# Input order, bias tables as long runs, modulation weights in later layers, and a register slice in a two-block transformer kernel

## The chip, the cores and the metric

One Trainium2 chip (trn2). The program runs on 8 cores at once. All of them compute the first block in full, each for itself; in the second block each core owns 32 of the 256 tokens. The metric is the device time in microseconds of the slowest core.

## The reference, cut to what matters

```python
def reference(x, meta_tokens, ..., final_norm_2):
    x = first_block(x, meta_tokens, rel_bias, ...)     # 256 tokens, 1024 features, 16 meta tokens in front
    return second_block(x, c_2, w_ada_2, ...)

def first_block(...):
    hn = rms_norm(h, ln_pre_mix)
    proj = hn @ w_in                                   # q, k, v of two attentions, forget logits
    o_a = swa_sink_attention(q_a, k_a, v_a, sinks, rel_bias)   # logits + tab[t5_bucket(distance)], window 128
    o_b = forgetting_attention(q_b, k_b, v_b, f_b)             # logits + cumulative log-sigmoids
    h = h + rms_norm(cat(o_a, o_b) @ w_out, ln_post_mix)
    gu = rms_norm(h, ln_pre_ffn) @ w_gate_up
    h = h + rms_norm((silu(gu[:F]) * gu[F:]) @ w_down, ln_post_ffn)     # F = 2816
    return h[:, 16:]

def second_block(x, c, w_ada, ...):
    mod = silu(c) @ w_ada + b_ada                      # 6 x 1024 values: shifts, scales, gates
    h = rmsnorm(x) * (1 + scale_a) + shift_a
    ...                                                # windowed and latent attention, gated residual
    h = rmsnorm(x) * (1 + scale_f) + shift_f
    x = x + gate_f * peer(h, w_query, sub_keys, expert_u, expert_v)     # 8 x 16 of 16384 experts per token
    return rmsnorm(x, final_norm)
```

Everything is float32. `b_w[i, j] = tab[t5_bucket(distance)]` depends on the distance alone, so a bias table of 128 x 256 is one line of values per head, read one step further for each row.

## The kernel before

**Layers and tiles.** Activations lie with their features on the partitions: `resid`, `x_high`, `x_low` are 128 x 8 chunks x tokens (272 with the meta tokens, 256 later). The weights come as 512 KB tiles of 128 output features, through a ring of 8 slots that SyncE's queue fills in order. A tile is numbered t: 13 of query and key (T_QK1), 5 of values, 8 of the output layer, 44 of the feed-forward layer, 22 of the down layer, 4 of the second block's kv (T_KV2), 8 of its queries (T_Q2), and so on. Slot t % 8 is fetched again once TensorE has used tile t - 8.

**Split products.** ScalarE writes `w_high` (the tile rounded; 4 slots, L618), VectorE writes `ring_low` (the remainder, in place of the tile, L1318), and each chunk takes three products: high x high (L938), high x low input (L939), low x high input (L940), so 24 for a tile. The down layer has the same three in L1092 to L1094. LEAD = 3: ScalarE and VectorE are three tiles ahead of TensorE. `layer` does one tile; `opening` does the first 3 (feed-forward) or 4 (kv) tiles together, chunk by chunk, since their input comes in four pairs of chunks (x_high by ScalarE, x_low by VectorE, each pair behind the norm). It waits for x_low of a pair before any product of it.

**Start.** SyncE issues tile 0, x in four quarters (L492), tiles 1 to 7 (L494). GpSimd's queue issues `rel`, the constants for the bias (one DMA of 32 rows), the condition row, and two small ones. TensorE warms up (L869), multiplies bucket table and `rel_bias` (L951, L952), and spreads the condition row over the partitions (L956); VectorE adds the mask (L1355, L1356) and copies the spread row (L1360) ahead of its first ring_low and x_low (L1366). Each engine works its instructions in this written order, so a wait holds all behind it. After tile 1 TensorE does the sum of squares (L885) and the forget logits (L967).

**Bias tables.** The bias line of 8 x 796 values goes to DRAM and comes back as five shifted tables (L527), in runs of 64 or 512 bytes; `add_bias` (L1431) adds them to the scores.

**Modulation.** `w_ada` is 48 pieces of 512 KB. GpSimd's queue fetches each into one of two slots (L531), one VectorE instruction multiplies and sums it (L1349, `modulation(n)` does the next n), and the fetch of piece j waits until piece j - 2 is used:

```python
def fetch_modulation(j):
    pool.wait_ge(s["ada_used"], j - 1)
    pool.dma_start(ada_slots[:, j % 2, :], w_ada[j]).then_inc(ada_landed[j % 2], 16)
```

Where `modulation` is called in VectorE's program says when a piece is used: 10 pieces (ADA_EARLY) in the query, key and value layers, 27 in the feed-forward layer, 11 in the down layer. From piece ADA_EARLY + 2 on the fetches stand behind the second block's constants, which wait for the end of the attention.

**Norms.** `prepare_sums` (L1484 to L1491) makes products and squares of a pair of outputs for TensorE's sums; the last one stands between the last output of a layer (`lin_out`, ScalarE L711) and the next norm. The norm then gives the pairs of the next input (VectorE L1509, L1511, L1592, ScalarE x_high L757, VectorE x_low L1582).

**Own tokens.** After the kv input VectorE picks its core's 32 tokens out of 256 by eight multiplications with a mark (L1605, L1602) and the factor by two more (L1615, L1618), then makes `own_h`, the input of the own queries (L1122). The last four of their weight tiles go into the slots of the kv tiles. Twelve later tiles (`late`, L543) go to a place of their own, by GpSimd's queue.

## Time and profile before

| | us |
|---|---|
| median of 3 runs (570.48 to 571.55) | 571.07 |
| the profiled execution's own time | 564.76 |
| span of its slowest core, core 0 (others 555.8 to 561.4) | 563.0 |
| TensorE busy (share of the span) | 469.9 (83%) |
| VectorE busy | 358.9 (64%) |
| ScalarE busy | 210.6 (37%) |
| GpSimd busy | 110.3 (20%) |

The page is that of core 0. A busy share is an average over stages: in most of the span TensorE has work without a gap, at the start, at the norms and in the last quarter (expert rows by DMA) it has not. The chain that ended last says which work set the end.

### The profile page before, as it was taken

To read this page: it belongs to the slowest core of one execution; us is meant where nothing else is said; L and a number is where in the kernel's file an instruction comes from. 1 tells how busy PE (TensorE), PEld (TensorE's weight loads), DVE (VectorE), ACT (ScalarE), POOL (GpSimd) and SP (SyncE) were. 2 spreads that over 40 slices of the span, in tenths; PEclk is the share of its full clock that TensorE was granted. 3 is DMA by queue.
4 is the path that set the end of the run, shared out by engine and by line. 5 is a ranking of instruction groups with operands and counts; after the bars stand their busy time and mean duration, and the time that the engine had idled before them with its cause. 6 is when DMAs were issued, how large, how long until landed. Compare 5 with 4: busy or idle time off the path is not lost.

```text
span 563.0 us, 8342 instructions; the slowest of 8 cores (555.8 to 563.0 us)
## 1 busy us (share of the span) xinstructions
PE 469.9 (83%) x3318; PEld 372.1 (66%) x3318; DVE 358.9 (64%) x739; ACT 210.6 (37%) x392; POOL 110.3 (20%) x143
## 2 busy tenths in 40 slices
PE   5799998999989999999999999799988502835355
PEld 1479986669969999999999999594544301211112
DVE  0669768767498697877797665894413969324342
ACT  1833336976535444444454444422312201100010
POOL 2400100000000111111111000400000587776500
PEclk9599999999989999999999999989769755976768
DMA  8979974008508999899889887699314599999970
GB/s 204 314 185 300 287 231 153 1 2 265 211 1 228 322 302 305 290 315 300 294 302 291 261 266 245 196 309 299 116 53 171 177 294 323 336 321 336 309 282 19
DMA packets 37030, 132.51 MB, mean 235 GB/s; under 512 B 4392, under 2 KB 4776, under 8 KB 36832
## 3 DMA queue, kind: packets, MB, share of 16 engines
q0 software_dynamic: 18848, 69.58, 38.2%
q1 hardware_dynamic: 18000, 62.35, 34.5%
q8 instruction: 26, 0.43, 0.3%
q14 instruction: 12, 0.10, 0.1%
q10 hardware_dynamic: 144, 0.06, 0.1%
HBM read 131.81 MB, written 0.16 MB: 234 GB/s over the span
## 4 chain that ended last, share of the span: by engine, by line
PE 66%; DMA 11%; DVE 9%; POOL 6%; issue 5%; ACT 2%; another core or an unknown queue 0%; DVEq 0%; POOLq 0%; ACTq 0%
PE psum L938 11%; PE psum L940 10%; PE psum L939 10%; DMA u_rows<-up_experts,expert 4%; POOL u_rows L547 4%; PE psum L1092 4%; PE psum L1093 4%; PE psum L1094 4%; PE psum L1285 3%; DMA v_rows<-down_experts,expert 3%; PE psum L1039 2%; PE psum L1122 2%; POOL v_rows L547 2%; DMA consts<-const 2%; PE psum L1025 2%
## 5 line engine op out<-in xcount | busy, mean ns | idle before, releaser
L938 PE MATMUL psum<-x_high,w_high 128*128 128x256 f32 (+1 forms) x536 | 153.2, 286 | 3.4 <-DVE x_low L1366 3.4
L940 PE MATMUL psum<-x_high,ring_low 128*128 128x256 f32 (+1 forms) x536 | 152.4, 284 | 0.0
L939 PE MATMUL psum<-x_low,w_high 128*128 128x256 f32 (+1 forms) x536 | 152.4, 284 | 0.0
L1318 DVE TENSOR_TENSOR ring_low<-ring,w_high 128x1024 fp32r<-128x1024 f32 x96 | 117.2, 1221 | 31.8 <-ACT w_high L618 31.8
L618 ACT ACTIVATE w_high<-ring 128x1024 fp32r<-128x1024 f32 x96 | 101.1, 1055 | 61.2 <-PE psum L940 41.3
L938 PEld LDWEIGHTS psum<-x_high,w_high 128*128 128x128 f32 x536 | 102.4, 191 | 7.3 <-issue 6.6
L940 PEld LDWEIGHTS psum<-x_high,ring_low 128*128 128x128 f32 x536 | 102.5, 191 | 0.0
L939 PEld LDWEIGHTS psum<-x_low,w_high 128*128 128x128 f32 x536 | 102.0, 190 | 0.1
L1285 PE MATMUL psum<-v_rows,weighted 128*32 128x512 f32 x128 | 47.0, 812 | 60.3 <-DMA v_rows<-down_experts,expert 29.5
L1285 PEld LDWEIGHTS psum<-v_rows,weighted 128*32 128x32 f32 x128 | 11.9, 137 | 95.0 <-issue 82.8
L531 POOL DMA_DIRECT2D ada_slots<-w_ada x46 | 24.4, 530 | 253.0 <-DVE modv L1349 253.0
L1815 DVE CUSTOM_DVE_ANT_0 u_rows<-u_rows,token_x 128x1024 f32<-128x1024 f32 x32 | 39.1, 1226 | 47.1 <-DMA u_rows<-up_experts,expert 35.5
L1349 DVE CUSTOM_DVE_ANT_0 ada_slots<-ada_slots,cond 128x1024 f32<-128x1024 f32 x48 | 58.5, 1221 | 16.2 <-DMA ada_slots<-w_ada 16.2
L547 POOL DMA_INDIRECT u_rows<-up_experts,expert x32 | 34.9, 1092 | 87.7 <-DVE expert L1781 78.2
L1092 PE MATMUL psum<-ffn_high,w_high 128*128 128x256 f32 x176 | 50.6, 287 | 0.6 <-DVE silu_sb L1551 0.6
L1093 PE MATMUL psum<-ffn_low,w_high 128*128 128x256 f32 x176 | 50.0, 284 | 0.0
L1094 PE MATMUL psum<-ffn_high,ring_low 128*128 128x256 f32 x176 | 49.9, 284 | 0.0
L547 POOL DMA_INDIRECT v_rows<-down_experts,expert x32 | 34.4, 1075 | 11.7 <-issue 8.2
L1092 PEld LDWEIGHTS psum<-ffn_high,w_high 128*128 128x128 f32 x176 | 33.5, 190 | 0.8 <-DVE silu_sb L1551 0.8
L1093 PEld LDWEIGHTS psum<-ffn_low,w_high 128*128 128x128 f32 x176 | 33.7, 192 | 0.1
L853 ACT ACTIVATE pick_w<-dots 128x4 f32<-128x4 f32 x8 | 1.6, 205 | 85.6 <-DVE dots L1815 57.9
L1094 PEld LDWEIGHTS psum<-ffn_high,ring_low 128*128 128x128 f32 x176 | 33.6, 191 | 0.0
(278 smaller groups left out, 633.9 us busy)
## 6 DMA issues: line engine op xcount, KB each, us to landing
ring<-weights SPq DMA_DIRECT2D x110, 512.0 KB, 6.1
ada_slots<-w_ada POOLq DMA_DIRECT2D x48, 512.0 KB, 6.6
late<-weights POOLq DMA_DIRECT2D x12, 512.0 KB, 13.2
ring<-weights_q SPq DMA_DIRECT2D x8, 384.0 KB, 5.2
bias<-bias_line POOLq DMA_DIRECT2D x3, 512.0 KB, 8.7
small_sb<-small POOLq DMA_DIRECT2D x1, 1536.0 KB, 12.6
resid<-x_t SPq DMA_DIRECT2D x4, 272.0 KB, 10.5
consts<-const POOLq DMA_DIRECT2D x1, 860.0 KB, 6.7
```

The lines of the kernel that those rows point to most:

```text
L547: pool.indirect_dma_start(out=rows_in[:, j % slots, :], out_offset=None, in_=table, in_offset=bass.IndirectOffsetOnAxis(ap=expert[:, j:j + ...
L618: nc.scalar.activation(w_high[:, u % HIGHS, :], ring[:, u % RING, :], ACT.Copy).then_inc(s["high_set"], 1)
L938: nc.tensor.matmul(b[:, 0:n], cut_cols(high, c), xh, start=(c == 0), stop=False)
L939: nc.tensor.matmul(b[:, 0:n], cut_cols(high, c), xl, start=False, stop=False)
L940: ins = nc.tensor.matmul(b[:, 0:n], cut_cols(low, c), xh, start=False, stop=(c == DC - 1))
L1092: nc.tensor.matmul(b[:, 0:N2], high, ffn_high[:, f, :], start=(f == 0), stop=False)
L1093: nc.tensor.matmul(b[:, 0:N2], high, ffn_low[:, f, :], start=False, stop=False)
L1094: ins = nc.tensor.matmul(b[:, 0:N2], low, ffn_high[:, f, :], start=False, stop=(f == FC - 1))
L1285: ins = nc.tensor.matmul(acc_banks[half][rows, :], weighted[:, j, :], v_rows[:, j % V_SLOTS, 512 * half:512 * (half + 1)], start=(j < GROU ...
L1318: nc.vector.tensor_tensor(ring_low[:, u % RING, :], ring[:, u % RING, :], w_high[:, u % HIGHS, :].bitcast(F32), ALU.subtract).then_inc(s[" ...
L1349: nc.vector.tensor_tensor_reduce(w, w, cond[:, :], 1.0, 0.0, ALU.mult, ALU.add, modv[:, j:j + 1]).then_inc(s["ada_used"], 1)
L1815: nc.vector.tensor_tensor_reduce(row, row, token_x[:, :], 1.0, 0.0, ALU.mult, ALU.add, dots[:, j:j + 1]).then_inc(s["dots_set"], 1)
```

## The change

- SyncE issues x in two halves of four chunks each (4352 bytes in a run of one partition) in place of four quarters. The condition row is the first DMA of ScalarE's queue. The constants that GpSimd's queue loads are only the used rows of three sections.
- TensorE spreads the condition row first; the bias products come after tile 0. ScalarE copies the spread row, after x_high and w_high of tile 1. VectorE adds the bias mask after the squares.
- The bias line has 542 values a head. It is stored in three parts; three loads bring them back with long runs (one run of up to 11.7 KB a partition: all heads, shifted by one value from partition to partition), and GpSimd lays them into the five tables. VectorE waits for that before the first fox table.
- ADA_EARLY is 3. Three pieces are used in the output layer, 27 in the feed-forward layer, 15 in the down layer.
- `opening` does the products with x_high of a pair of chunks first and those with x_low after; the last bank's products of the first pair come behind those of the others.
- A register holds the first own token (read in the down layer); the own tokens and their factors are two copies of a slice at that register.

```diff
-ADA_EARLY = 10
+ADA_EARLY = 3
...
-BIAS_OWN = (0, 255, 0, -127)
-BIAS_PREV = (255, 255, P, -127)
-BIAS_META1 = (510, 143, META + P, -127)
-BIAS_META0 = (653, 143, META, -127)
-N_BIAS = 796
+BIAS_REAL = (0, 3 * P - 1, 2 * P - 1)
+BIAS_META0 = (BIAS_REAL[1], P + META - 1, P + META - 1)
+BIAS_META1 = (BIAS_META0[0] + BIAS_META0[1], META, P + META)
+N_BIAS = BIAS_META1[0] + META
...
-    put("own_block", np.broadcast_to((np.arange(CORES) == core).astype(np.float32), (P, CORES)))
+    put("own_at", np.full((P, 1), core * OWN, np.uint32).view(np.float32))
...
+        real_rows = put("real_rows", [P, HEADS, BIAS_REAL[1]], fox_at)
+        assert HEADS * BIAS_REAL[1] <= HEADS * (2 * N1 - P)
+        meta0_rows = put("meta0_rows", [P, HEADS, BIAS_META0[1]], lin_at)
+        meta1_rows = put("meta1_rows", [P, HEADS, META], lin_at + HEADS * BIAS_META0[1])
+        assert HEADS * (BIAS_META0[1] + META) <= DC * N2
...
-            for q in range(4):
-                sp.dma_start(resid[:, 2 * q:2 * q + 2, :], x_t[:, 2 * q:2 * q + 2, :]).then_inc(x_landed[q], 16)
+            for q in range(2):
+                sp.dma_start(resid[:, 4 * q:4 * q + 4, :], x_t[:, 4 * q:4 * q + 4, :]).then_inc(x_landed[q], 16)
...
-            pool.dma_start(rel_sb[0:BUCKETS, :], rel).then_inc(s["bias_in_landed"], 16)
-            pool.dma_start(consts1[0:BUCKETS, FEW_ROWS:], const1[0:BUCKETS, FEW_ROWS:]).then_inc(s["bias_in_landed"], 16)
-            pool.dma_start(cond[0:1, :], cond_row).then_inc(s["cond_landed"], 16)
             pool.dma_start(w_f_sb, w_f).then_inc(s["first_landed"], 16)
             pool.dma_start(bf_sb[0:HEADS, :], b_f).then_inc(s["first_landed"], 16)
+            pool.dma_start(rel_sb[0:BUCKETS, :], rel).then_inc(s["bias_in_landed"], 16)
+            for name, rows in (("bucket", BUCKETS), ("bmask", HEADS)):
+                at, n = CONST1[name]
+                pool.dma_start(consts1[0:rows, at:at + n], const1[0:rows, at:at + n]).then_inc(s["bias_in_landed"], 16)
+            at, n = CONST1["select"]
+            pool.dma_start(consts1[0:HEADS, at:at + n], const1[0:HEADS, at:at + n]).then_inc(s["select_landed"], 16)
             pool.wait_ge(s["bias_vec_set"], 2)
-            pool.dma_start(bias_line, bias_vec[0:HEADS, :]).then_inc(s["bias_stored"], 16)
-            for q in range(4):
-                pool.wait_ge(x_landed[q], 16)
+            bias_parts = ((BIAS_REAL, real_rows, 2 * P), (BIAS_META0, meta0_rows, META), (BIAS_META1, meta1_rows, META))
+
+            def line_of(part, pattern):
+                return bass.AP(bias_line.tensor, bias_line.offset + HEADS * part[0], pattern)
+
+            for part, rows, used in bias_parts:
+                at, n, _ = part
+                pool.dma_start(line_of(part, [[n, HEADS], [1, n]]), bias_vec[0:HEADS, at:at + n]).then_inc(s["bias_stored"], 16)
+            pool.wait_ge(s["bias_stored"], 16 * 3)
+            for part, rows, used in bias_parts:
+                n = (HEADS - 1) * part[1] + used
+                pool.dma_start(rows[:, :, :].rearrange("p h k -> p (h k)")[:, 0:n],
+                               line_of(part, [[part[1] > META, P], [1, n]])).then_inc(s["bias_tables_landed"], 16)
+
             for j in range(2):
                 pool.dma_start(ada_slots[:, j, :], w_ada[j]).then_inc(ada_landed[j], 16)
-            pool.wait_ge(s["bias_stored"], 16)
-            for table, k0, nk, at in ((bias1, 0, P, BIAS_OWN[0]), (bias1, P, P, BIAS_PREV[0]), (bias1, 2 * P, META, BIAS_META1[0]),
-                                      (bias0, 0, P, BIAS_OWN[0]), (bias0, P, META, BIAS_META0[0])):
-                shifted = bass.AP(bias_line.tensor, bias_line.offset + at, [[1, P], [N_BIAS, HEADS], [1, nk]])
-                pool.dma_start(table[:, :, k0:k0 + nk], shifted).then_inc(s["bias_tables_landed"], 16)
+
+            def lay_bias():
+
+                pool.wait_ge(s["bias_tables_landed"], 16 * 3)
+                for dst, src in ((bias1[:, :, 0:P], real_rows[:, :, P:2 * P]), (bias1[:, :, P:2 * P], real_rows[:, :, 0:P]),
+                                 (bias1[:, :, 2 * P:N1], meta1_rows[:, :, :]), (bias0[:, :, 0:P], real_rows[:, :, P:2 * P]),
+                                 (bias0[:, :, P:N1 - P], meta0_rows[:, :, 0:META])):
+                    nc.gpsimd.tensor_copy(dst, src).then_inc(s["bias_laid"], 1)
 
             def fetch_modulation(j):
                 pool.wait_ge(s["ada_used"], j - 1)
                 pool.dma_start(ada_slots[:, j % 2, :], w_ada[j]).then_inc(ada_landed[j % 2], 16)
 
+            lay_bias()
...
+            act.dma_start(cond[0:1, :], cond_row).then_inc(s["cond_landed"], 16)
...
-                act.wait_ge(x_landed[q], 16)
+                act.wait_ge(x_landed[q // 2], 16)
                 for c in (2 * q, 2 * q + 1):
                     ins = nc.scalar.activation(x_high[:, c, :], resid[:, c, :], ACT.Identity, scale=vcols("pre_mix")[:, c:c + 1])
                 ins.then_inc(s["x_high_set"], 1)
+            high_to(2)
+            act.wait_ge(s["cond_spread"], 1)
+            for half in range(2):
+                nc.scalar.activation(cond[:, 512 * half:512 * (half + 1)], bank[5 + half][:, :], ACT.Copy).then_inc(s["cond_set"], 1)
             for q in range(4):
-                if q % 2 == 0:
-                    high_to(2 + q // 2)
+                if q == 2:
+                    high_to(3)
                 square(squares[:, 2 * q:2 * q + 2, :], resid[:, 2 * q:2 * q + 2, :])
...
             def opening(banks, t0, new_input):
 
                 tiles = []
-                for c in range(DC):
-                    if c % 2 == 0:
-                        pe.wait_ge(s["x_low_set"], 4 * new_input + c // 2 + 1)
-                    xh, xl = x_high[:, c, 0:N2], x_low[:, c, 0:N2]
-                    for i, b in enumerate(banks):
-                        if c == 0:
+
+                def by_high(q, which):
+                    pe.wait_ge(s["x_high_set"], 4 * new_input + q + 1)
+                    for i in which:
+                        if q == 0:
                             tiles.append(split_tile(t0 + i))
                         high, low = tiles[i]
-                        nc.tensor.matmul(b[:, 0:N2], cut_cols(high, c), xh, start=(c == 0), stop=False)
-                        nc.tensor.matmul(b[:, 0:N2], cut_cols(high, c), xl, start=False, stop=False)
-                        ins = nc.tensor.matmul(b[:, 0:N2], cut_cols(low, c), xh, start=False, stop=(c == DC - 1))
-                        if c == DC - 1:
+                        for c in pair(q):
+                            nc.tensor.matmul(banks[i][:, 0:N2], cut_cols(high, c), x_high[:, c, 0:N2], start=(c == 0), stop=False)
+                            nc.tensor.matmul(banks[i][:, 0:N2], cut_cols(low, c), x_high[:, c, 0:N2], start=False, stop=False)
+
+                def by_low(q, which):
+                    pe.wait_ge(s["x_low_set"], 4 * new_input + q + 1)
+                    for i in which:
+                        for c in pair(q):
+                            ins = nc.tensor.matmul(banks[i][:, 0:N2], cut_cols(tiles[i][0], c), x_low[:, c, 0:N2], start=False, stop=(c == DC - 1))
+                        if q == DC // 2 - 1:
                             ins.then_inc(s["tile_used"], 1)
+
+                ready, later = range(min(len(banks), HIGHS - 1)), range(HIGHS - 1, len(banks))
+                for q in range(DC // 2):
+                    for which in ((ready, later) if q == 0 else (range(len(banks)),)):
+                        by_high(q, which)
+                        by_low(q, which)
...
-            pe.wait_ge(s["bias_in_landed"], 16 * 2)
-            hot = cst1("bucket", BUCKETS)
-            nc.tensor.matmul(bank[4][0:HEADS, 0:512], rel_sb[0:BUCKETS, :], hot[:, 0:512], start=True, stop=True)
-            nc.tensor.matmul(bank[5][0:HEADS, 0:N_BIAS - 512], rel_sb[0:BUCKETS, :], hot[:, 512:N_BIAS],
-                             start=True, stop=True).then_inc(s["bias_summed"], 1)
             pe.wait_ge(s["cond_row_set"], 1)
             for half in range(2):
-                ins = nc.tensor.matmul(bank[2 + half][:, :], ones[0:1, :], cond[0:1, 512 * half:512 * (half + 1)], start=True, stop=True)
+                ins = nc.tensor.matmul(bank[5 + half][:, :], ones[0:1, :], cond[0:1, 512 * half:512 * (half + 1)], start=True, stop=True)
             ins.then_inc(s["cond_spread"], 1)
-            pe.wait_ge(s["cond_set"], 2)
             for j in range(N_QK1):
                 linear(R_QK1 + j, T_QK1 + j, qk1_cols(j), 0 if j == 0 else None)
+                if j == 0:
+                    pe.wait_ge(s["cond_set"], 2)
+                    pe.wait_ge(s["bias_in_landed"], 16 * 3)
+                    hot = cst1("bucket", BUCKETS)
+                    nc.tensor.matmul(bank[4][0:HEADS, 0:512], rel_sb[0:BUCKETS, :], hot[:, 0:512], start=True, stop=True)
+                    nc.tensor.matmul(bank[5][0:HEADS, 0:N_BIAS - 512], rel_sb[0:BUCKETS, :], hot[:, 512:N_BIAS],
+                                     start=True, stop=True).then_inc(s["bias_summed"], 1)
...
-            dve.wait_ge(s["bias_summed"], 1)
-            m = cst1("bmask", HEADS)
-            nc.vector.tensor_tensor(bias_vec[0:HEADS, 0:512], bank[4][0:HEADS, :], m[:, 0:512], ALU.add).then_inc(s["bias_vec_set"], 1)
-            nc.vector.tensor_tensor(bias_vec[0:HEADS, 512:N_BIAS], bank[5][0:HEADS, 0:N_BIAS - 512], m[:, 512:N_BIAS],
-                                    ALU.add).then_inc(s["bias_vec_set"], 1)
-            dve.wait_ge(s["cond_spread"], 1)
-            for half in range(2):
-                nc.vector.tensor_copy(cond[:, 512 * half:512 * (half + 1)], bank[2 + half][:, :]).then_inc(s["cond_set"], 1)
...
-            modulation(2)
...
-                if next_low[0] % 2:
-                    modulation(1)
...
+            dve.wait_ge(s["bias_laid"], 5)
...
-                    dve.wait_ge(s["bias_tables_landed"], 16 * 5)
...
                 prepare_sums(q, R_OUT1)
+                if q < 3:
+                    modulation(1)
...
+            dve.wait_ge(s["second_landed"], 2 * 16)
+            own_at = nc.vector.value_load(cst2("own_at", slice(0, 1)).bitcast(U32), min_val=0, max_val=N2 - OWN)
...
-                    if next_low[0] % 2 and next_low[0] < T_KV2:
+                    if next_low[0] % 3 and next_low[0] < T_KV2:
                         modulation(1)
+                if q in (1, 2):
+                    modulation(1)
...
-            mark = cst2("own_block")
-            for b in range(CORES):
-                cols = slice(b * OWN, (b + 1) * OWN)
-                if b:
-                    settle()
-                    step(nc.vector.scalar_tensor_tensor(out=own_resid[:, :, :], in0=resid[:, :, cols], scalar=mark[:, b:b + 1],
-                                                        in1=own_resid[:, :, :], op0=ALU.mult, op1=ALU.add))
-                else:
-                    step(nc.vector.tensor_scalar(own_resid[:, :, :], resid[:, :, cols], mark[:, b:b + 1], None, ALU.mult))
+            step(nc.vector.tensor_copy(own_resid[:, :, :], resid[:, :, bass.ds(own_at, OWN)]))
...
-            step(nc.vector.tensor_tensor(own_pick[:, :, :], next_rstd.rearrange("p (b t) -> p t b", t=OWN),
-                                         mark.unsqueeze(1).broadcast_to([P, OWN, CORES]), ALU.mult))
-            settle()
-            step(nc.vector.tensor_reduce(own_rstd[:, :], own_pick[:, :, :], AX_X, ALU.add))
+            step(nc.vector.tensor_copy(own_rstd[:, :], next_rstd[:, bass.ds(own_at, OWN)]))
```

## Rows read from the trace of the kernel before

**Rows 1.** The page: the chain that ended last, by engine.
```profile
PE 66%; DMA 11%; DVE 9%; POOL 6%; issue 5%; ACT 2%; another core or an unknown queue 0%; DVEq 0%; POOLq 0%; ACTq 0%
```

**Rows 2.** That chain in order of time: start us, us, what.
```profile
2.02 11.53 DMA consts<-const
...
13.59 1.87 PE psum L951 x2
15.46 0.95 PE psum L952 x2
16.41 3.72 PE psum L956 x4
```

**Rows 3.** Windows: length, busy time and count of each engine, granted clock, DMA.
```profile
23.50:29.00 5.50, 5.45 (x25) 5.48 (x26) 5.50 (x11) 1.99 (x3) 4.42 (x5) 0.50 0.81 217
29.00:60.00 31.00, 31.00 (x237) 27.99 (x236) 23.56 (x39) 11.78 (x15) 2.69 (x5) 1.00 0.86 256
```

**Rows 4.** Timelines, end of the down layer: start, us, engine, line, [idle before].
```profile
343.83 1.06 ACT L618 ACTIVATE w_high<-ring 128x1024 fp32r<-128x1024 f32 x1 [0.63 <-PE psum L1094]
346.76 1.06 ACT L618 ACTIVATE w_high<-ring 128x1024 fp32r<-128x1024 f32 x1 [1.87 <-PE psum L1094]
...
355.77 0.47 ACT L711 ACTIVATE lin_out<-psum,vec 128x256 f32<-128x256 f32 x1
...
355.99 1.22 DVE L1349 CUSTOM_DVE_ANT_0 ada_slots<-ada_slots,cond 128x1024 f32<-128x1024 f32 x1
...
357.14 0.69 DVE L1484 TENSOR_TENSOR normed<-resid,lin_out 128x512 f32<-128x512 f32 x1
```

**Rows 5.** Timelines around the two openings, ScalarE and VectorE.
```profile
167.21 0.64 ACT L626 ACTIVATE x_high<-normed 128x512 fp32r<-128x512 f32 x1 [2.10 <-DVE normed L1308]
...
170.62 0.39 ACT L743 ACTIVATE silu_sb<-psum 128x256 f32<-128x256 f32 x1 [1.48 <-PE psum L915]
...
373.55 0.91 ACT L757 ACTIVATE x_high<-normed,modv 128x256 fp32r<-128x256 f32 x2 [2.00 <-DVE normed L1592]
...
375.68 3.61 DVE L1602 SCALAR_TENSOR_TENSOR own_resid<-resid,consts,own_resid 128x256 f32<-128x256 f32 x7
```

**Rows 6.** The chain behind the kv opening.
```profile
378.43 5.25 DMA ring<-weights_q
```

**Rows 7.** Tile resid until 24 us: issues (ns, first and last start), landings.
```profile
L492 SPq DMA_DIRECT2D resid<-x_t x4: 421/428/557, 1.2 to 2.6; - x4
...
DMA to landing us min/median/max: 8.4/10.5/11.9
```

**Rows 8.** DMA issues until 24 us: size, median us to landing.
```profile
vec<-vectors ACTq DMA_DIRECT2D x1, 54.5 KB, 5.6
...
cond<-cond_row POOLq DMA_DIRECT2D x1, 4.0 KB, 11.2
```

**Rows 9.** Timelines of the head.
```profile
13.74 1.06 ACT L592 ACTIVATE cond<-cond 1x1024 f32<-1x1024 f32 x1 [11.28 <-DMA cond<-cond_row]
...
17.07 3.39 ACT L640 ACTIVATE x_high<-resid,vec 128x272 fp32r<-128x272 f32 x8
...
22.49 3.39 DVE L1366 SCALAR_TENSOR_TENSOR x_low<-resid,vec,x_high 128x272 fp32r<-128x272 f32 x8
...
31.73 2.00 PE L885 MATMUL psum<-squares,ones 128*128 128x272 f32 x8
```

**Rows 10.** Tile bias, 20 to 100 us: landings of its five loads.
```profile
DMA to landing us min/median/max: 8.1/9.8/12.2
```

**Rows 11.** Timelines: GpSimd's memset, and VectorE's first fox table.
```profile
0.74 0.20 POOL L510 MEMSET ones<- 128x128 f32 x1 [0.29 <-POOLq L1907]
...
73.89 0.50 DVE L1449 SCALAR_TENSOR_TENSOR fox<-psum,cum_q,consts 128x272 f32<-128x272 f32 x1 [0.29 <-PE psum L975]
```

**Rows 12.** DMA issues, 288 to 345 us (down layer).
```profile
ada_slots<-w_ada POOLq DMA_DIRECT2D x9, 512.0 KB, 6.1
```

**Rows 13.** DMA issues, 162 to 288 us (feed-forward layer).
```profile
ada_slots<-w_ada POOLq DMA_DIRECT2D x26, 512.0 KB, 6.9
```

**Rows 14.** Tile late: landings of its twelve loads.
```profile
DMA to landing us min/median/max: 7.0/13.2/19.9
```

28 lines of the change are left out of this document (19 added, 9 removed).

## The prediction

> **What bounds the kernel now.** I read the chain that ended last, by engine, and then in order of time. TensorE holds 66% of it [rows 1], so an edit pays only where it moves TensorE's start, fills a gap between two TensorE stretches, or shortens a wait in one of them. Of the chain's first 24 us TensorE's real work is nothing: it waits for the bias constants until 13.59, multiplies the bias table (1.87 us and 0.95 us), spreads the condition row (3.72 us) [rows 2], and its first split product starts at 23.5 [rows 3]. From there to the end of the value layer the windows show no idle TensorE (31.00 of 31.00 us busy from 29 on) [rows 3]. VectorE does less than that (23.56 of 31 us), so ten modulations of 1.22 us taken out of there [rows 4] free an engine that sets nothing. Three other places matter: the end of the down layer, where products wait behind two modulations [rows 4]; the two openings after a norm, where TensorE waits for x_low before it does anything [rows 5]; and the second block's query weights, which can be fetched only when the kv products have freed the ring [rows 6].
>
> **The head.** Before, the order of arrival is: x quarters issued from 1.2 us, landing 8.4 to 11.9 us later, so the last at about 14.5 [rows 7]; the vectors after 5.6 us; the condition row, fourth in GpSimd's queue behind 327 KB of constants, after 11.2 us [rows 8]. ScalarE sits in front of the condition row until 13.74, and only 3.33 us later, at 17.07, starts x_high [rows 9] (Silu, table load, w_high of tile 0). After the change the condition row is the first DMA of ScalarE's queue; I give it the vectors' 5.6 us, so it is there at 6.3. The 327 KB become three short pieces (bucket 32 x 2.2 KB, mask, select), and x comes in 256 runs of 4352 bytes instead of 512 of 2176.
>
> Working it forward: Silu 6.3, x_high from 6.3 + 3.33 = 9.6, eight of them 3.39 us, end 13.0 if x is there by 9.6 (first half) and 11.3 (second half). I take that: the bytes up to x's end fall by a ninth (327 KB of 1,927 become about 120), x's packets by half. x_low has a first piece after ring_low of tile 0 and then follows at 3.39 us for four pairs [rows 9]: 10.8 to 14.2. Tile 0 then ends at 14.9 at TensorE's upper level (the last pair is 6 products of 0.12 us, a tile of 24 being 2.93 us from one w_high start to the next [rows 4]), or at 16.9 at the lower one (24 products at twice that behind 11.7). ScalarE meanwhile does w_high of tile 1 (1.06 us [rows 4]) and two copies of the condition, which VectorE did before; nearest row 0.47 for 256 columns from PSUM [rows 4], so 0.6 to 0.9 each: 15.6. These copies are now in front of TensorE's bias products, which have moved from ahead of tile 0 to behind it (1.87 + 0.95 us at the low level, 1.4 at the high). Tile 1 runs 17.0 to 19.9. The squares (four on ScalarE, two more w_high between) need until about 19.8. So the sum of squares, which began at 31.73 [rows 9], begins at about 20.1: **11.6 us earlier**. Behind it everything is the same TensorE work at the same rate.
> Bounds: if x lands no earlier than before (14.5), x_high of the last pair ends at 15.4 and tile 1, which lands behind x, is multiplied by 22.3: 9.4 us. If the condition row is there at 4.5 and x by 8, ScalarE runs 1.8 us ahead: 13.4 us. The granted clock was 0.50 from 23.5 to 29 and 1.00 after [rows 3], so the lower level cost 2.7 us before; whether the head now has it shorter is inside these bounds.
>
> **Bias tables.** The vector is finished after the squares' adds, near 21. Three stores, three loads and five GpSimd copies follow. Loads took 8.1 to 12.2 us to land [rows 10]; store and load together 18, so the copies start near 40. GpSimd's only row of this kind is a memset of 128 columns, 0.20 us [rows 11]; the three large copies have 1024 columns (1.6 us each) and the small ones 128, in all 5.2 us. Upper end four times that, 21. The bounds leave no loss on the path: VectorE now asks for them before the first fox table, which stood at 73.89 [rows 11] and moves to 62. Cost **0**, cover 17 us (1 at the upper end). Two weight fetches leave GpSimd after the loads; the next is first needed in the value layer. The loads (some 2 MB) stand beside a ring that is eight tiles ahead.
> The Trainium skill, page "SBUF — State Buffer", section "SBUF: two separate sides", says that GpSimd shares a port pair with VectorE, and that a GpSimd operation which reads SBUF and a VectorE operation with two SBUF inputs shut each other out for the whole instruction. No row of before has such a pair; the sum by that rule is the same unless VectorE's spare time is used up, which is a rival below.
>
> **Modulations.** Early ones 10 -> 3, then 3 in the output layer, 27 in the feed-forward layer as before, 15 instead of 11 in the down layer. Output layer: VectorE has gaps there, and only its last preparation of the sums is on the path: 0. Down layer, end: products started at 357.14 behind two modulations, lin_out ended at 356.24 [rows 4]. One modulation remains, so they start when lin_out is there: **0.9 us**. Down layer, pace: two slots, so one modulation per half of (landing + 1.2 use + 0.3 hand-over, an estimate). Landing had a median of 6.1 us in this layer and 6.9 in the feed-forward layer [rows 12, 13], where fetches are as dense as they will be here. So 3.8 to 4.2 us each; the new order asks for one per 4.15 us (14 from about 292.8 to 346.7). ring_low is three tiles ahead of its use, a tile is 2.93 us (two w_high starts [rows 4]), less 2.4 for w_high and ring_low: 6.4 us of cover. 13 steps of 0.1 are 1.3 us: **0**, but with little room.
>
> **Openings.** TensorE now multiplies by x_high as soon as it is there and by x_low after. Feed-forward: last x_high ended at 167.84, 12 products and then 6 at 0.12 us give 170.0; before, the first tile was free at 170.62 [rows 5]. **0.5 us**. Second block: last x_high at 374.46 [rows 5], 16 + 8 products give 377.4, first tile free at 376.8; before 378.43 [rows 6]. 1.7 us. What follows is late too: own queries wait for weights fetched into the slots just freed, 5.25 us [rows 6]. With the 0.9 above these fetches go out 2.6 us earlier, into a stretch where twelve late tiles are still landing (up to 19.9 us after issue [rows 14]). If the DMA engines are full the gain there is nearly 0, if not 2.6; I take the middle nearer to full, **1.5 us for both together**. The edit of the own tokens takes 3.61 us of slices [rows 5] off VectorE just there, replaced by two copies; it hides behind those fetches and is needed for the 1.5, but adds 0. The register load is at the start of the down layer, under the 6.4 us of cover: 0, at most 2 us of cover.
>
> **Sum.** 11.6 + 0.5 + 1.5 = 13.6 us. The profiled execution took 564.76 us (span 563.0); it should come to about 551.2. The runs' median is 571.07, 6.3 above the profile, which I carry along unchanged: 571.07 - 13.6 = 557.5 us.
>
> **Rivals.**
> (a) The down layer becomes bound by modulation fetches. The added fetches slow one another. At 8.2 us landing a modulation costs 4.85 us; 13 x 0.7 = 9.1 of lag, less 6.4 cover, and the last weights then come late too: 3 to 5 us lost, about 561.5. For it: landings up to that length; against: median 6.9 at equal density.
> (b) The other side: the same queue at its end. The gain is gone when the lag is 13.6 + 6.4 = 20 us, 1.54 us a step over 4.15, which is a landing of 9.9 us. From there on the kernel is slower than before, by 6.5 us for each further us of landing: at 10.5, 575. No median is near it.
> (c) TensorE stays at its lower level through both first tiles and x lands as before: the head gives 9.4 and less, about 560.
> (d) VectorE and GpSimd shut each other out. Copies at the upper end (21 us) against VectorE's free time in that stretch (7.4 us [rows 3], and 7 modulations of 1.22 gone) lose some 5 us: 562.5. Against it: the price of the memset, a quarter of that end. The rule of the Trainium skill quoted above speaks for it.
>
> **How the numbers follow.** Forecast 0.68; (a) 0.13; (b) 0.05; (c) 0.10; (d) 0.04. Of its own the forecast has 553 to 560: head 9.4 to 13.4, down end with own queries 0 to 2.6, FFN opening 0 to 0.6. The range takes in (a), (c) and most of (d): 552.5 to 563. A measurement of this kernel can tell 0.2% from no change. Faster 0.94, same 0.02, slower 0.04: only (b) reaches the last two.
>
> **What the profile after would show.** First split product near 11 to 12 us, sums of squares near 20, fox tables near 62 with no wait before them, products of the last pair in the down layer right behind lin_out, an idle time of VectorE for ada_slots in the down layer, but none of TensorE; first query fetch of the freed slots about 1.7 us sooner after the norm, and own products waiting longer for it. I would be wrong if TensorE waits for ring_low in the down layer, or if after the head it waits for tiles.

## The result, and the profile after

The changed kernel takes 560.71 us in the median of its five runs (four of them 559.77 to 560.82), the kernel before, run beside it, 570.48 (569.35 to 571.55). That is **9.8 us faster**, inside the range of 552.5 to 563 and 3 us above the forecast of 557.5. The ratio is 0.984, interval 0.981 to 0.987, which by itself makes 9 us (7.4 to 10.6).

How far the profiles stand for the runs: the profiled execution of after is one of its ordinary ones (560.82). That of before (564.76) was faster than any timed beside it, so these two traces differ by only 3.9 us. The traces tell in which stretch time went; for its amount I use many executions. Since in some executions, whatever the kernel, the cores of a die run at a lower clock and take longer, I use beside ratios the **core mean**: the mean span of all cores whose mean granted clock in an execution was at least 0.885, over all executions of a kernel on that chip (22 to 129 spans, standard error 0.4 to 0.9 us).

Stretches of both traces, mean over the eight cores, in us, read from the starts of the named instructions:

```
                                        before    after
start to first split product             21.4     11.5
first product to sum of squares           7.7      9.4
sum of squares to first fox table        42.2     42.2
fox table to last lin_out, output layer  77.7     77.8
output layer's end, norm, to FFN product  9.4      8.1
feed-forward layer                      128.5    130.3
down layer                               67.4     68.0
down layer's end to first kv product     10.6      8.2
kv products                              12.6     12.5
last kv to first own query product        2.7      2.1
own queries to expert lookup             52.8     55.7
lookup to end                           125.9    127.2
```

The gain is made in the first 20 us, and small amounts are won and lost at eight other places. Before, core 0 (the core of the rows ahead of the prediction) reached its first product at 23.5 us; the other seven at 19.5 to 22.5. After, the eight do so at 10.5 to 12.1. The 9.4 us of the second line hold one core apart: core 7 took 12.3, having waited twice for x_low (1.9 and 0.96 us) and stayed at the lower clock up to 22 us; the other seven took 8.5 to 9.6. In the mean over the cores the two traces differ by 5.9 us (558.9 to 553.0). The last line says nothing of the change: from lookup to end the traces of the experiments below, which have the same code there, lie 2.6 us apart.

The chain that ended last, its head, core 2 of after (start us, us, what); it answers to [rows 2]:

```profile
0.74 0.52 ACTq L615
1.29 8.54 DMA vec<-vectors
9.86 0.94 ACT x_high L666 x2
10.91 0.93 DVE x_low L1404 x2
11.84 0.14 issue
11.97 0.55 PE psum L982
```

The constants and the condition row are gone from the chain. In their place stand the vectors. ScalarE's timeline shows how (it answers to [rows 9]):

```profile
2.98 1.06 ACT L618 ACTIVATE cond<-cond 1x1024 f32<-1x1024 f32 x1
...
5.35 1.06 ACT L644 ACTIVATE w_high<-ring 128x1024 fp32r<-128x1024 f32 x1
9.86 1.76 ACT L666 ACTIVATE x_high<-resid,vec 128x272 fp32r<-128x272 f32 x4 [3.45 <-DMA vec<-vectors]
12.09 1.76 ACT L666 ACTIVATE x_high<-resid,vec 128x272 fp32r<-128x272 f32 x4 [0.47 <-DMA resid<-x_t]
13.80 1.06 ACT L644 ACTIVATE w_high<-ring 128x1024 fp32r<-128x1024 f32 x1
14.77 1.07 ACT L671 ACTIVATE cond<-psum 128x512 f32<-128x512 f32 x2
```

Silu runs at 2.98, not at 6.3. The vectors, whose 5.6 us of landing I had taken over from [rows 8], need 8.5, and ScalarE idles 3.45 us for them. The x halves land 8.5 and 10.4 us after their issue.

Windows of the same core (length, busy time of PE, PEld, DVE, ACT, POOL, granted clock, DMA share, GB/s), against [rows 3]:

```profile
8.00:10.00 2.00, 1.05 (x3) 0.19 (x1) 0.00 (x0) 0.14 (x1) 0.00 (x0) 1.00 0.91 258
10.00:12.00 2.00, 0.03 (x1) 0.06 (x1) 1.09 (x3) 1.61 (x4) 0.00 (x0) 0.75 1.04 337
12.00:14.00 2.00, 2.00 (x9) 2.00 (x10) 1.60 (x5) 1.92 (x5) 0.00 (x0) 0.50 0.99 323
14.00:16.00 2.00, 2.00 (x12) 2.00 (x11) 1.90 (x3) 2.00 (x4) 0.00 (x0) 0.50 0.91 305
16.00:18.00 2.00, 2.00 (x8) 1.24 (x8) 1.10 (x4) 2.00 (x4) 0.00 (x0) 0.54 1.00 346
18.00:20.00 2.00, 2.00 (x16) 1.58 (x15) 2.00 (x4) 1.91 (x3) 0.00 (x0) 1.00 1.10 356
```

TensorE idles 2.9 us before its first product here, and the clock falls to its lower level (0.50, 1.2 GHz) for the whole first tile: 24 products at 0.21 us instead of 0.12. On the eight cores it idles 1.3 to 3.1 us at this place, and on all of them the clock falls: over the first 5 us from the first product it is 0.50 to 0.67 in the mean.

GpSimd's bias copies and VectorE's first fox table (they answer to [rows 11]):

```profile
42.75 3.04 POOL L551 COPY bias<-real_rows 128x1024 f32<-128x1024 f32 x2 [11.94 <-DMA meta_rows<-bias_line]
45.74 0.29 POOL L551 COPY bias<-meta_rows 128x128 f32<-128x128 f32 x1
45.97 1.04 POOL L551 COPY bias<-real_rows 128x1024 f32<-128x1024 f32 x1
46.96 0.29 POOL L551 COPY bias<-meta_rows 128x128 f32<-128x128 f32 x1
```

```profile
63.74 0.50 DVE L1490 SCALAR_TENSOR_TENSOR fox<-psum,cum_q,consts 128x272 f32<-128x272 f32 x1 [0.34 <-PE psum L1020]
```

The copies take 4.7 us and end 16 us before the first fox table, which waits for TensorE's product and not for them.

The feed-forward layer: what core 2 waits for from 150 to 290 us (waited for, total us, times, longest):

```profile
DVE ada_slots L1395 <- DMA ada_slots<-w_ada: 20.3, 12, 3.4
...
PE psum L1138 <- DVE silu_sb L1593: 2.6, 1, 2.6
PE psum L982 <- DVE ring_low L1364: 2.5, 1, 2.5
```

VectorE stands in front of modulation pieces for 20.3 us, and on two occasions the wait reaches TensorE (2.6 and 2.5 us). The layer takes 133.8 us on this core, 128.2 on core 7.

The end of the down layer and the own queries, against [rows 4, 6]: first VectorE's and ScalarE's timeline, then the chain.

```profile
351.12 1.22 DVE L1395 CUSTOM_DVE_ANT_0 ada_slots<-ada_slots,cond 128x1024 f32<-128x1024 f32 x1
...
352.54 0.69 DVE L1524 TENSOR_TENSOR normed<-resid,lin_out 128x512 f32<-128x512 f32 x1 [0.20 <-ACT lin_out L741]
```

```profile
352.04 0.47 ACT L741 ACTIVATE lin_out<-psum,vec 128x256 f32<-128x256 f32 x1
```

```profile
372.12 0.96 PE psum L953 x8
373.49 0.43 SPq L508
373.96 8.00 DMA ring<-weights_q
```

The sums now start as soon as lin_out is there, and the kv products begin 2.4 us sooner; but the fetch of the own queries' weights takes 8.00 us in the chain where it took 5.25.

### The profile page after: what moved, and what is told of

Same layout as the page of the kernel before. It is cut to its first block, busy times and chain, and to the rows that moved or that the text cites. A ratio compares the mean times of both kernels' runs of the same rounds, so it can differ in the third digit from the quotient of the medians.

```text
span 559.0 us, 8345 instructions; the slowest of 8 cores (545.1 to 559.0 us)
## 1 busy us (share of the span) xinstructions
PE 470.3 (84%) x3318; PEld 371.2 (66%) x3318; DVE 354.1 (63%) x729; ACT 212.1 (38%) x394; POOL 114.3 (20%) x149
## 3 DMA queue, kind: packets, MB, share of 16 engines
q0 software_dynamic: 18688, 69.73, 38.6%
## 4 chain that ended last, share of the span: by engine, by line
PE 59%; DMA 12%; POOL 11%; DVE 10%; issue 5%; ACT 3%; SPq 0%; ACTq 0%; DVEq 0%; POOLq 0%
PE psum L982 10%; PE psum L984 10%; PE psum L983 9%; POOL u_rows L572 6%; DMA ada_slots<-w_ada 5%; DMA u_rows<-up_experts,expert 4%; POOL v_rows L572 4%; PE psum L1138 4%; PE psum L1140 4%; PE psum L1139 4%; PE psum L1085 2%; PE psum L1168 2%; PE psum L1331 2%; PE psum L1071 2%; DMA vec<-vectors 2%
## 5 line engine op out<-in xcount | busy, mean ns | idle before, releaser
L572 POOL DMA_INDIRECT u_rows<-up_experts,expert x32 | 38.4, 1201 | 86.9 <-DVE expert L1815 77.5
L572 POOL DMA_INDIRECT v_rows<-down_experts,expert x32 | 31.8, 994 | 11.8 <-issue 9.4
## 6 DMA issues: line engine op xcount, KB each, us to landing
small_sb<-small POOLq DMA_DIRECT2D x1, 1536.0 KB, 14.2
real_rows<-bias_line POOLq DMA_DIRECT2D x1, 1468.5 KB, 10.5
```

The source lines that it names most:

```text
L572: pool.indirect_dma_start(out=rows_in[:, j % slots, :], out_offset=None, in_=table, in_offset=bass.IndirectOffsetOnAxis(ap=expert[:, j:j + ...
```

## The experiments

Every kernel is the changed one with the edit shown. Four ran on each of two chips, two on each of two more, always beside the kernel before.

```
                  core mean, us   against before     ratio, or times with all cores at 0.885 and more, us
before            559.8 to 560.4
mod_early         567.5           +7.7               ratio 1.015 (1.011 to 1.019)
mod_even          566.4           +6.6               573.0, 573.1
old_opening       551.3           -8.5               557.8, 559.8
old_own           548.9           -11.0              558.7, 559.1
early_first       560.1           -0.4               -
mod_spread        549.5           -10.9              554.3
vec_first         549.7           -10.7              555.5, 556.7
x_quarters        549.7           -10.7              ratio 0.987 (0.977 to 0.998)
old_head          558.3           -2.1               ratio 0.997 (0.994 to 1.000)
head_warm         549.7           -10.8              ratio 0.983 (0.980 to 0.986)
combined          550.0           -10.2              -
bias_short        553.8           -6.3               562.3, 562.9
```

A difference of under 2 us between two of these core means tells nothing (standard error about 1). The changed kernel itself was run on another chip, where before was slower too (570.48 against 566 to 568 us here); it has a core mean of 552.5 there. As its value on these chips I take 549.7, that of the three variants which change little (vec_first, x_quarters, head_warm): 10.7 below before. That is an estimate; the changed kernel did not run there.

**mod_early: the pieces back in the early layers.**

```diff
-ADA_EARLY = 3
+ADA_EARLY = 10
+            modulation(2)                      # ahead of the gate's arithmetic
+                if next_low[0] % 2:
+                    modulation(1)              # query and value layers
-                if q < 3:
-                    modulation(1)              # output layer
-                    if next_low[0] % 3 ...     # down layer, back to % 2
-                if q in (1, 2):
-                    modulation(1)
```

> The changed kernel with the modulations back where they were: ten pieces in the query, key and value layers, none in the output layer, 27 and 11 after. GpSimd lays the bias tables behind the fetch of piece 7, so that the copies don't hold the early fetches. Theory A (the moved pieces cost by the pace of their fetches): the stalls of TensorE in the down layer go, 0 to 2 us by core, the second modulation at its end comes back with 0.9 us, the sum is between 1.5 us faster and 1 us slower than the changed kernel, 560 to 561. Theory B (the early pieces held something in the head): 3 us or more slower than the changed kernel.

Measured: the kernel lost all its gain and 7.7 us more. Sum of squares to fox table took 60.5 us instead of 42.2; the down layer was at 67.2, and the second modulation at its end cost 0.8 us. Theory A has these two right and the total wrong; theory B has the size (3 us or more slower), but the loss lies behind the head and not in it. What core 0 waits for from 15 to 80 us:

```profile
DVE ada_slots L1396 <- DMA ada_slots<-w_ada: 19.0, 2, 17.9
...
PE psum L983 <- DVE ring_low L1365: 16.8, 1, 16.8
```

VectorE takes its instructions in order. The first piece, fetched by GpSimd behind the bias tables (issued at 28.9 us), is used at 44.9; ring_low stands behind it, and TensorE behind ring_low. In the kernel before GpSimd's queue has another order (core 0):

```profile
18.40 1.07 POOL L522 DMA_DIRECT2D ada_slots<-w_ada  x2
24.02 4.42 POOL L527 DMA_DIRECT2D bias<-bias_line  x5 [4.54 <-DMA bias_line<-bias_vec]
40.08 0.56 POOL L531 DMA_DIRECT2D ada_slots<-w_ada  x1 [11.64 <-DVE modv L1349]
```

There two pieces go out ahead of the tables and are used at 38.6, and the third goes out when the tables have landed; VectorE waits for none. With the head early and the tables ahead of the pieces the old places are no longer free: **moving the modulations is what lets the earlier head count**.

**mod_even: early pieces, and one per step in the feed-forward layer** (22 pieces there, not 27): `modulation(2 if j % 4 == 3 else 1)` becomes `modulation(1)`, and the early ones as in mod_early.

> The changed kernel with the pieces spread evenly: ten early, three in the output layer, one for each of the 22 steps of the feed-forward layer (27 before), 13 in the down layer. Theory A (the feed-forward layer's 27 pieces ask for one per 4.4 us, which is what two slots can give, and VectorE's waits for them reach TensorE): no TensorE wait above 1 us in that layer on any core, its length back to 127 to 128 us on all cores where the changed kernel has 128 to 134, so 2 to 4 us faster than the changed kernel. Theory B (these stalls come from elsewhere): within 1 us of it.

Measured: the same loss before the fox table, so the total of theory A is missed; but the feed-forward layer took 127.6 us on all eight cores, and none of VectorE's waits for pieces (0.2 to 4.4 us on four cores, none on the others) reached TensorE. So the 0 to 6 us per core above 127.5 are the price of 27 pieces. The kernel before has 27 too (127.2 to 130.3), and mod_early with its old places took 130.1 in the mean.

**early_first: pieces 0 and 1 fetched ahead of the bias tables**, places as in mod_early.

```diff
+            for q in range(2):
+                pool.wait_ge(x_landed[q], 16)
+            for j in range(2):
+                pool.dma_start(ada_slots[:, j, :], w_ada[j]) ...
             pool.wait_ge(s["bias_vec_set"], 2)
```

> The modulation pieces stand where they stood before the change (two of them ahead of the forgetting gate's arithmetic, seven in the query and value layers, one per step in the output-free rest), and the fetches of pieces 0 and 1 are issued right after x has landed, ahead of GpSimd's wait for the bias vector; the copies into the bias tables follow fetch 7. Everything else is as in the changed kernel. Theory 1 (the 18 us of the experiment with early modulations came only from pieces 0 and 1 being fetched behind the bias tables): sums of squares to fox tables is back to 42 to 44 us, the feed-forward layer is 127.5 to 130 us as in the two experiments with these places, and the time is 0.5 to 2 us below the changed kernel's, near 559. Rival (the head now starts 10 us earlier, so even early fetched pieces hold VectorE up, or their 4 us fetches slow x low parts and weights): sums of squares to fox tables above 46 us, the time 564 or more. Rival 2 (the pieces' places make no difference): within 0.5 us of the changed kernel.

Measured: 52.7 us to the fox table, still 10.5 too many: pieces 0 and 1 are used without a wait at 26.1 and 27.2, but piece 2, issued behind the tables at 30.1, only at 47.4, after a wait of 14.2 us (core 0). The theory falls, the rival holds: of mod_early's 18.3 us the order of the first two fetches makes 7.8, and behind 2 MB of tables a piece needs 16 us and more wherever the first two stand. The old places and the long-run tables behind a late head were not run together, so how much of the 10.5 belongs to the early head alone is open.

**mod_spread: four pieces back, but late enough.**

```diff
-ADA_EARLY = 3
+ADA_EARLY = 7
+                if next_low[0] in (11, 12, 14, 15):
+                    modulation(1)
-                modulation(2 if j % 4 == 3 else 1)
+                modulation(2 if j in (9, 19) else 1)
```

> As the changed kernel, but four of the moved pieces go back into the query and value layers, late enough to have landed (at remainder tiles 11, 12, 14 and 15), so the feed-forward layer has 24 instead of 27. Theory A (VectorE's pieces are too dense for the fetches in the feed-forward layer): that layer takes 128 us on every core instead of 128 to 134, nothing is lost before the fox tables (42.2 us), and the time falls by 1 to 3 us against the changed kernel. Rival (what holds the feed-forward layer is the chip's shared bandwidth, not this kernel's pieces): no change within 0.5 us. Rival 2 (early pieces wait for GpSimd as in the experiment with early modulations): the fox tables come over 3 us later and the time is above the changed kernel's.

Measured on cores 0 to 3, whose clock was over 0.885: the feed-forward layer took 127.6 to 128.9 us, VectorE's wait there on core 2 was 6.2 us and TensorE's 0.6 instead of 5.1. Of this about 1.3 us came back in the layers before: up to 43.3 instead of 42.2 us to the fox table, 77.6 to 80.7 behind it. One execution, 554.3 us, is the lowest of all; in the core mean no gain can be told from vec_first or x_quarters. The mechanism is shown, its worth in the total is open between 0 and 2 us.

**old_opening and old_own: one part each undone.** The opening again waits for each x_low before anything; the own tokens again by eight masked slices.

> The changed kernel with the old opening, which waits for x_low of a pair before any product of it. Prediction: 0.5 us later in the feed-forward layer, 1.7 us later at the end of the kv products, of which some 1 us reaches the own queries: 1.5 us slower than the changed kernel. Rival: the own queries' weights are bound by full DMA engines, so only 0.5 us slower.

> The changed kernel with the old pick of the own tokens (eight multiplications with a mark). own_h is then there 4.3 us later, near 376.8 where TensorE reached the own queries at 374.8, but the last four weight tiles bind until 382. Prediction: 0 to 1 us slower. Rival: VectorE's extra 4.3 us push the rope and the latent behind it, 2 us or more slower.

Measured: without the new opening the two norms' stretches are longer (9.4 and 10.0 us instead of 8.1 and 8.2). What is left of that: the end of the three opening tiles comes 19.6 us behind the last lin_out of the output layer instead of 18.7, and from the last lin_out of the down layer to the lookup it takes 79.2 us instead of 78.5. These 1.6 us agree with the core mean, 1.6 us above 549.7 with an error of 0.8, and with the expectation; the rival's 0.5 is not excluded. Part of it is the clock: in the first 6 us of the two openings it was 0.72 on seven and five of the eight cores of old_opening (before: five and four), and 1.00 on all cores with the new opening. The pick of the own tokens moved the first own product by 2.3 us and not the end of the stretch: with the new pick the own products wait up to 3 us longer for their weights. It is worth nothing by itself.

**vec_first: vectors ahead of the condition row** (the two lines 615 and 616 exchanged).

> As the changed kernel with one edit: on ScalarE's queue the vectors are fetched ahead of the condition's row. Theory (ScalarE's wait of 3.45 us for the vectors sets the first product): the vectors land 1.5 to 3 us sooner, the first high part of x is limited by x itself (0.5 us after the second half at most), the first product comes 1 to 3 us sooner than 11.5 us, and the time falls by 0.5 to 2 us. Rival (x lands at 9.4 us in its second half, so the last high part and with it the sums of squares stay where they are; or Silu of the condition is late instead): first product up to 1 us sooner, sums of squares at 20 to 20.5 us as in the changed kernel, time the same within 0.5 us. Rival 2 (the transfers share the engines, so order does not matter and the vectors still take 8.5 us): nothing moves at all.

Measured: first product at 11.2 us instead of 11.5, sum of squares at 20.1. The chain of core 0:

```profile
1.19 8.60 DMA resid<-x_t
9.79 0.02 issue
9.81 0.02 ACTq L664
9.82 0.05 issue
9.87 0.94 ACT x_high L666 x2
```

Now x itself is what ScalarE waits for: its first high part starts at 9.87 us, as it did behind the vectors (9.86 on core 2). The first rival holds: two waits ended together, and the row named only the later one. The theory's 1 to 3 us are not there.

**x_quarters: x in four transfers again, order new.**

> As the changed kernel with one edit: x is fetched in four quarters, as before the change, not in two halves; the order of the queues stays the new one. Theory (what made the head faster is the order of the transfers and that the first layer no longer waits for the bias sums and the condition, not the size of x's transfers): first product and sums of squares within 0.7 us of the changed kernel, time the same within 0.5 us. Rival (longer runs are what brought x sooner): the last quarter lands 1 to 3 us later than the second half did and the sums of squares and the time follow by as much.

Measured: first product at 10.1 us, 1.4 sooner, which the theory did not expect; sum of squares at 21.4, 0.5 later, as it did. In between TensorE waits for the later quarters (on core 2 it is busy 0.98 to 1.22 of each 2 us from 10 to 16), and the clock falls to 0.50 there from 16 to 20 us. The rival's 1 to 3 us are not there: the order of the queues made the head faster, not the length of the runs.

**old_head: the old order of the first 20 us, all other parts new** (x in quarters; condition row fourth in GpSimd's queue; bias sums and condition ahead of the first product on TensorE and VectorE). The shorter constants and the shorter bias line stay new.

> The changed kernel with the old order of its first 20 us: x in quarters, the condition's row fetched by GpSimd behind the bias inputs and ahead of the gate's weights, the bias sums and the spread condition ahead of the first product on TensorE, and VectorE's bias vector and condition copies ahead of its first remainder. The long-run bias tables, the moved modulations, the new openings and the own-token slice stay. Theory (the whole gain is the head's, 8 to 9 us in the cores' mean): first product at 19.5 to 22.5 us, fox tables near 71, and the time lies 7 to 10 us above the changed kernel's and within 1.5 us of the kernel before on the same chip. Rival (the bias tables as long runs, or the openings, carry part of it): first product as said, but the time is 3 us or more below the kernel before.

Measured: first product at 20.1, sum of squares at 27.8, ratio 0.997. The old order costs 8.6 us of the 10.7 in the core mean, and 2.1 are left for everything else (error of each 0.6). But this kernel's sum of squares is 1.3 us ahead of that of the kernel before (29.1), since the constants are still the short ones: the larger part of the 2.1 is the head's too. The rival's 3 us are not reached.

**head_warm: TensorE kept busy before the first product.**

```diff
             ins.then_inc(s["cond_spread"], 1)
+            stay_warm(bank[0], 2)
             for j in range(N_QK1):
```

> The changed kernel with two more idle 128x512 products by ones (1.2 us each) on TensorE between the spreading of the condition and the first product of x, where it idles 2.9 us; they add nothing to the result. Theory (the 24 products that took 0.21 us each at a granted clock of 0.50 did so because TensorE stood idle just before them): the clock stays at 1.00 through the first layer, its products take 0.11 to 0.12 us, first product to sums of squares falls from 8.4 to 9.4 us to 6 to 7, the first product starts at most 0.5 us later, and the time falls by 1 to 2.5 us. Rival 1 (VectorE's and ScalarE's splitting of x sets the pace at 0.6 to 0.9 us per chunk): the clock is 1.00 but TensorE waits between its products and the sums of squares come under 0.7 us sooner. Rival 2 (the clock falls whatever is done at 10 us): granted clock 0.50 from 11 to 17 us all the same, the time within 0.3 us.

Measured, the same windows on core 2:

```profile
8.00:10.00 2.00, 2.00 (x6) 0.73 (x5) 0.21 (x1) 1.26 (x4) 0.00 (x0) 1.00 1.01 290
10.00:12.00 2.00, 2.00 (x12) 1.31 (x11) 1.53 (x4) 1.42 (x5) 0.00 (x0) 1.00 0.96 322
12.00:14.00 2.00, 1.55 (x12) 1.30 (x12) 1.74 (x4) 1.89 (x5) 0.00 (x0) 1.00 0.98 330
14.00:16.00 2.00, 1.78 (x10) 0.87 (x10) 1.67 (x2) 2.00 (x6) 0.00 (x0) 1.00 1.04 317
```

The clock stays at 1.00, products take 0.12 us, and from the first product to the sum of squares it takes 8.0 us in the mean (7.3 to 8.4 on seven cores, 10.3 on core 5, where the clock fell at 18 us all the same) instead of 9.4; the sum of squares comes 1.3 us sooner. Part of the theory and part of the first rival hold: TensorE now waits 0.45 us for x_low. The ratio of 0.983 and that of the changed kernel, 0.984, can't be told apart.

**combined: head_warm, mod_spread and vec_first at once.**

> Three edits on the changed kernel at once: two idle products after the condition is spread (clock kept up through the first layer), four modulation pieces back in the query and value layers at remainder tiles 11, 12, 14 and 15 (24 instead of 27 in the feed-forward layer), and the vectors ahead of the condition's row on ScalarE's queue. Theory (the three are independent: 1.4 us in the cores' mean from the head, about 2 us from the feed-forward layer, 0.3 us from the vectors): sums of squares at 18.5 to 19.5 us, feed-forward 128 us on all cores, the time 2.5 to 4.5 us below the changed kernel's 560.7 and 0.978 to 0.982 of the kernel before. Rival (what one phase gains is lost to contention in the next, as with the own queries): the same as with the idle products alone, 0.983.

Measured: core mean 10.2 us below before; the theory's further 2.5 to 4.5 us are not there, and the rival can't be told apart from it. On cores 0 to 5, whose clock was over 0.885, the feed-forward layer took 127.6 to 129.6 us, but the down layer up to 71.2. A version that is surely better than the changed kernel was not found.

**bias_short: the tables by five shifted transfers of short runs, no copies.**

```diff
-            for part, rows, used in bias_parts:    # 3 long-run loads
+            for table, k0, nk, part, skip in (...): # 5 loads, rows of 128 or 16 values
+                at, n, _ = part
+                pool.dma_start(table[:, :, k0:k0 + nk], bass.AP(..., [[n > META, P], [n, HEADS], [1, nk]]))
-            lay_bias()
```

> The changed kernel with the bias tables fetched as before the change: five shifted short-run transfers into the two tables, behind the bias vector's store, and no copies by GpSimd. Theory (the tables are wanted only after 62 us and both ways have 15 us of cover, so the long runs are worth nothing): sums of squares to fox tables 42.2 us, the time within 0.5 us of the changed kernel's. Rival (the short runs take most of the queues' time for 20 us from 20 us on, so that the first weights and modulation pieces come late): TensorE waits for weights in the query and value layers and the fox tables come 1 to 5 us later.

Measured: the theory falls. Sum of squares to fox table took 47.1 us (42.5 to 50.1), the core mean stands 4.1 us above those of x_quarters and head_warm, and the best executions took 562.3 and 562.9. That is the size of the rival; its reason is another. Windows and one piece of the chain of core 6:

```profile
38.00:42.00 4.00, 4.00 (x36) 4.00 (x35) 2.60 (x3) 1.25 (x2) 0.00 (x0) 1.00 2.25 70
42.00:46.00 4.00, 4.00 (x35) 4.00 (x35) 0.70 (x2) 0.00 (x0) 0.00 (x0) 1.00 0.00 0
...
58.00:62.00 4.00, 1.43 (x7) 1.28 (x6) 1.58 (x2) 1.74 (x2) 0.00 (x0) 0.84 1.03 343
```

```profile
34.25 24.02 DMA ring<-weights
```

A weight tile takes 24 us, and TensorE empties the ring (1.43 us busy in the last window). What TensorE lacked was not the tables but the weights behind them. A window counts a DMA packet where it starts, so the share of 2.25 and the 0.00 behind it mean packets that start before 40 us and last until 47 to 49. The trace has 16 such packets on this core, one for each DMA engine: 4096 bytes of GpSimd's queue that took 8.9 to 9.6 us each, where the median packet took 0.16. All eight cores have 16 of them (4.3 to 9.8 us).

They fit one of the five loads, the third, into the last 16 columns of `bias1` (the meta tokens). Its step from partition to partition is 0 here (`n > META` is false for BIAS_META1), so 128 partitions read the same 512 bytes in runs of 64. It landed 19.1 us after its issue, at 49.6, just behind the last of these packets; in the kernel before, where the source moves on by one value for each partition, the third load took 9.8 us. First bias_short, core 6, then before, core 0:

```profile
DMA to landing us min/median/max: 19.1/19.1/19.1
```

```profile
DMA to landing us min/median/max: 9.8/9.8/9.8
```

Short runs alone don't do it: the fifth load has runs of 64 bytes too, with a step of one value, and no packet of that length; the five short-run loads of before [rows 10] have none over 2.8 us. So bias_short does not fetch the tables as before the change, and what it lost can't be put down to short runs. That the repeated source is the cause is argued from these landings and not tried; what the long runs are worth stays open.

## Why the prediction was right, and where it was not

**Head, 11.6 us predicted, 8.2 measured in the mean of the cores: the term that was mis-sized.** The time after was met: sum of squares forecast at 20.1, measured at 20.6 on the median core (20.9 in the mean). The time before was not: I took 31.73 from core 0, which started 1 to 4 us later than the others; the mean of all eight was 29.05. The runs time the slowest core, but which core is slowest at the end is not settled in the first 20 us. Inside the forecast two errors cancelled: the condition row came in 2 us, not 5.6, and the vectors in 8.5, not 5.6. Rival (c) was half right: the clock was at its lower level through the first tile, worth 2.3 us by its 24 products and 1.3 in head_warm, but x landed sooner.

**Bias tables, 0: right.** The copies took 4.7 us for 5.2 estimated, with 16 us of cover for 17. But I asked only who waits for the tables, and not what stands behind them in the queues: in mod_early and early_first it is the modulation pieces, in bias_short the weights.

**Modulations.** Output layer 0: 77.8 for 77.7. Down layer 0: 0.6 lost in the trace, and mod_early with its 11 pieces is at 67.2 again; rival (a) in small. The 0.9 at its end is there (0.8 in mod_early). I had costed the feed-forward layer at nothing because its pieces stay 27. It lost 1.8 us in the mean, 1.4 counted from the end of its opening. The moved pieces are not shown to be the reason: mod_early has 130.1 with the old places, and landing is as before (6.9 us, 7.1 after [rows 13]); one trace of before, with 0 to 3 us by core, does not settle it. And taking pieces from the early layers was not free relief of an idle engine: they would have cost 10 to 18 us there (early_first, mod_early).

**Openings and down layer's end, 0.5 + 1.5 = 2.0 us: the second half mis-sized.** The end of the feed-forward opening came 0.9 us sooner behind the last lin_out, for 0.5; the clock, which I had left out, is part of that. At the down layer's end the kv products start 2.4 us sooner and the own products 3.1, but from the last lin_out to the lookup it is 78.7 us before and 78.5 after. Of the 1.5 us 0.2 are left in this pair of traces, and up to 1 in most of those of the experiments: the own queries' fetch took 8.00 us for 5.25 in the chain, which I had weighed at half and which took nearly all.

**Own tokens, 0**: right. **Rival (d)**: its mechanism is there, its size is not. On core 2 two 128x1024 copies took 3.04 us together and a third alone 1.04; on core 5, where a copy came first, VectorE's ring_low took 1.85 us instead of 1.22:

```profile
44.69 1.85 DVE L1364 TENSOR_TENSOR ring_low<-ring,w_high 128x1024 fp32r<-128x1024 f32 x1 [2.50 <-ACT w_high L644]
```

The later instruction waited for the earlier, for at most 1 us, on an engine with idle time; nothing of it reached TensorE. By the rule cited from the Trainium skill ("SBUF — State Buffer", "SBUF: two separate sides") this is the whole-instruction lock, and here the traces agree. VectorE's qk step, with one input from PSUM and one from SBUF, took its usual 0.41 us beside a copy on the same core.

**The base.** Before's profiled execution and its runs differed by 6.3 us, and I carried that along. After's differ by none: its profile should have been 551.2 by the sum and was 560.8. The difference belonged to one execution, as far as these runs show. In the mean of the cores the two traces differ by 5.9 us where 13.6 were forecast: 3.4 are missing in the head, 1.0 in the opening with the feed-forward layer, 0.6 in the down layer, 1.3 at its end, and 1.3 in the last stretch.

## What to carry to other kernels

A stretch that starts earlier takes the cover off everything that was hidden beside it: check for each fetch and each in-order instruction behind the start (here the modulation pieces, 10 to 18 us) whether it moves along. An experiment that puts an old access pattern into new data has to be read as a pattern: here one step became 0. On eight cores take a stretch's start from all cores, not from the one that the page shows. And when a wait ends within half a microsecond of another, removing one of them gives next to nothing (0.3 us in vec_first).

## What the runs showed of the hardware

- A load of 64 KB in which 128 partitions read the same 512 bytes in runs of 64 took 19.1 us to land, beside 16 packets of 8.9 to 9.6 us, one on each DMA engine; a 512 KB tile issued before them took 24.0 us, where 8.7 is the median of after (20 to 60 us). The load of the same size with a source shifted by one value a partition took 9.8 us (bias_short, core 6; before, core 0).
- A 4 KB transfer issued first, at 0.74 us, was there at 2.98 us or before; the 54.5 KB behind it, 0.55 us later, took 8.5.
- TensorE's clock went to 0.50 on all eight cores behind a gap of 1.3 to 3.1 us without a product, and stayed at 1.00 until the sum of squares on seven of eight when idle products filled most of that gap. In the openings it was 0.72 on up to seven cores with the old order of products and 1.00 on all with the new one.
- A GpSimd copy of 128x1024 takes 1.04 us, and about 2.0 when it meets a VectorE operation on two SBUF tiles.
